# The order of gates, decays and adaLN part 11 in a gated recurrence

### Which function is being tuned?

```python
def rglru_block(h, wy, by, wx, bx, cw, cb, wa, ba, wi, bi, lam, wo, bo):
    bsz, s, _ = h.shape
    y = jax.nn.gelu(h @ wy + by)
    u = causal_depthwise_conv(h @ wx + bx, cw, cb)
    uh = u.reshape(bsz, s, LRU_HEADS, LRU_HEAD_DIM)
    r = jax.nn.sigmoid(jnp.einsum("bshi,hij->bshj", uh, wa) + ba).reshape(bsz, s, D_RNN)
    ig = jax.nn.sigmoid(jnp.einsum("bshi,hij->bshj", uh, wi) + bi).reshape(bsz, s, D_RNN)
    log_a = -LRU_C * r.astype(jnp.float32) * jax.nn.softplus(-lam.astype(jnp.float32))
    a = jnp.exp(log_a)
    mult = jnp.sqrt(-jnp.expm1(2.0 * log_a))
    b_term = mult * (ig * u).astype(jnp.float32)
    _, hs = lax.associative_scan(_lin_combine, (a, b_term), axis=1)
    return (hs.astype(h.dtype) * y) @ wo + bo
```

### What was edited?

The gate products of the four heads go into eight banks, so none waits for a bank. ScalarE does all sixteen sigmoids and then all decays; the sigmoids of the recurrence gate no longer wait for the end of the convolution, and those of the input gate have a semaphore of their own (`ig_ready`). `ada_cols(10)` and `ada_back(10)` move behind the gates. `ada_rows(11)` is split: its first half stands on VectorE between the decay terms and the scans, its second half behind the scans; `ada_cols(11)` stands in the middle of the output projection. On the issuing engine two guessed loads change places.

```diff
             guess(1, 1)
+            sp.wait_ge(gate_mm, HEADS)
+            guess_aside(1, 3, (0, 1))
             sp.wait_ge(ada_used, 2 * 11 + 2)
             guess(1, 0)
-            sp.wait_ge(gate_mm, HEADS)
-            guess_aside(1, 3, (0, 1))
...
-                pool.wait_ge(rg_ready, 4 * (h + 1))
+                pool.wait_ge(ig_ready, 2 * (h + 1))
...
-            ada_back(10)
-
...
-                act.wait_ge(rg_ready, 4 * h + 4)
+                act.wait_ge(rg_ready, 2 * h + 2)
...
-            for h in range(HEADS):
+            def recurrence(h):
                 act.wait_ge(gate_mm, h + 1)
+                for j in range(2):
+                    a.activation(Dd[:, 2 * h + j, :], ps[:, 2 * h, j * T:(j + 1) * T], ACT.Sigmoid,
+                                 bias=pcol(PAR_B["ba"] + 2 * h + j)).then_inc(rg_ready, 1)
+
+            def input_gate(h):
                 act.wait_ge(u_ready, DC)
                 for j in range(2):
-                    n = 2 * h + j
-                    a.activation(Dd[:, n, :], ps[:, 2 * (h % 2), j * T:(j + 1) * T], ACT.Sigmoid,
-                                 bias=pcol(PAR_B["ba"] + n)).then_inc(rg_ready, 1)
-                    a.activation(vflat[:, n, :], ps[:, 2 * (h % 2) + 1, j * T:(j + 1) * T], ACT.Sigmoid,
-                                 bias=pcol(PAR_B["bi"] + n)).then_inc(rg_ready, 1)
-                if h == 1:
-
-                    decay(0)
-                    decay(1)
-            decay(2)
-            decay(3)
-            ada_back(11)
+                    a.activation(vflat[:, 2 * h + j, :], ps[:, 2 * h + 1, j * T:(j + 1) * T], ACT.Sigmoid,
+                                 bias=pcol(PAR_B["bi"] + 2 * h + j)).then_inc(ig_ready, 1)
+
+            recurrence(0)
+            recurrence(1)
+            input_gate(0)
+            input_gate(1)
+            recurrence(2)
+            input_gate(2)
+            recurrence(3)
+            input_gate(3)
+            for h in range(HEADS):
+                decay(h)
+            ada_back(10)
             for h in range(HEADS):
                 act.wait_ge(b2_ready, h + 1)
                 a.activation(H[:, 2 * h:2 * h + 2, :], H[:, 2 * h:2 * h + 2, :], ACT.Sqrt, scale=-1.0).then_inc(b_ready, 1)
+            ada_back(11)
             norm_squares(3)
...
-            def ada_rows(part):
+            def ada_rows(part, halves=(0, 1)):
...
-                dve.wait_ge(ada_used, 2 * part)
+                dve.wait_ge(ada_used, 2 * part + halves[0])
...
-                for h in range(2):
+                for h in halves:
...
-            ada_rows(11)
...
                 dve.wait_ge(b2_ready, h + 1)
+            ada_rows(11, (0,))
             for h in range(HEADS):
...
             dve.wait_ge(hs_ready, DC)
+            ada_rows(11, (1,))
             ada_rows(12)
...
-            ada_cols(10)
             pe.wait_ge(s_wab, 32)
             for h in range(HEADS):
                 pe.wait_ge(u_ready, 2 * h + 2)
                 if h < 2:
                     pe.wait_ge(ux_ready, 4 * h + 4)
-                else:
-                    pe.wait_ge(rg_ready, 4 * (h - 1))
+                elif h == 3:
+                    pe.wait_ge(cols_ready, 10)
...
-                            last = mm(ps[:, 2 * (h % 2) + w, j * T:(j + 1) * T], wab[:, w, h, k, j * P:(j + 1) * P],
+                            last = mm(ps[:, 2 * h + w, j * T:(j + 1) * T], wab[:, w, h, k, j * P:(j + 1) * P],
...
-            ada_cols(11)
+            pe.wait_ge(rg_ready, 2 * HEADS)
+            pe.wait_ge(ig_ready, 2 * HEADS)
+            ada_cols(10)
             pe.wait_ge(s_wo, 16)
-            pe.wait_ge(rg_ready, 4 * HEADS)
-            proj_all(rgw[2], B, hs_ready, 0, o_mm, after=lambda ch: mean_square(3, ch))
+            proj_all(rgw[2], B, hs_ready, 0, o_mm, between=lambda: ada_cols(11), after=lambda ch: mean_square(3, ch))
```

More of the change, by code:

```diff
@@ L273, in trunk @@
         q_mm, q_ready, g_in, g_sig, y_ready = sem("q_mm"), sem("q_ready"), sem("g_in"), sem("g_sig"), sem("y_ready")
+        ig_ready = sem("ig_ready")
         gate_mm, rg_ready, ta_ready, nk_in, nk_exp, nk_ln, nk_ready = (sem(n) for n in (
```

### Where does the old version spend its time?

One profiled execution on the slowest core, in us unless ns is written; L12 is line 12 of the kernel. 1 busy time (PEld: TensorE's weight loads), 2 busy tenths in 40 slices (PEclk: granted clock), 3 DMA queues, 4 the chain that ended last, 5 costly groups with the idle time before them and its releaser, 6 DMA issues.

```text
span 1339.6 us, 18052 instructions
## 1 busy us (share of the span) xinstructions
PE 1000.0 (75%) x6388; PEld 549.9 (41%) x6388; DVE 599.5 (45%) x1006; ACT 363.7 (27%) x406; POOL 58.8 (4%) x83
## 2 busy tenths in 40 slices
PE   6999997847766766786779969776766756656767
PEld 4786774613312312231247858644312212212315
DVE  2683756334334423443442796641344243334334
ACT  2213331232223212332332260213222222223232
POOL 0000200000000000000000630011000000000000
PEclk8899987968968977877899979788788788889989
DMA  9939864999898999989999985719889999999992
GB/s 349 315 148 393 321 255 167 422 382 374 351 422 356 376 423 422 400 330 391 420 416 398 409 330 227 283 70 422 338 332 421 422 422 421 422 421 423 421 421 89
DMA packets 88436, 473.11 MB, mean 353 GB/s; under 512 B 11560, under 2 KB 22344, under 8 KB 41544
## 3 DMA queue, kind: packets, MB, share of 16 engines
q1 hardware_dynamic: 87800, 472.29, 87.3%
q10 hardware_dynamic: 592, 0.23, 0.1%
HBM read 603.57 MB, written 1.05 MB: 451 GB/s over the span
## 4 chain that ended last, share of the span: by engine, by line
PE 43%; DMA 34%; DVE 13%; SPq 4%; issue 3%; ACT 2%; DVEq 1%; ACTq 0%
DMA wbuf<-in_moe_w_down 15%; DMA wbuf<-in_moe_w_up 15%; PE ps L1607 13%; PE ps L1642 8%; PE ps L1424 4%; DVE wbuf L1240 3%; DVE wbuf L1237 3%; PE ps L1437 2%; DMA adabuf<-in_ada_w 2%; PE ps L1584 2%; PE ps L1444 2%; SPq L426 2%; PE ps L1578 2%; SPq L473 1%; DMA wbuf<-in_ada_w 1%
## 5 line engine op out<-in xcount | busy, mean ns | idle before, releaser
L1607 PE MATMUL ps<-wbuf,rowsum 128*32 128x512 f32 x2368 | 355.2, 761 | 233.3 <-DVE wbuf L1240 225.3
L703 ACT ACTIVATE wbuf<-wbuf 128x2048 f32 x102 | 194.6, 1911 | 453.9 <-DMA wbuf<-in_moe_w_up 230.2
L1607 PEld LDWEIGHTS ps<-wbuf,rowsum 128*32 128x32 f32 x2368 | 97.3, 152 | 487.1 <-issue 236.8
L1237 DVE COPY wbuf<-wbuf 128x2048 f32 x102 | 125.0, 1226 | 331.6 <-DMA wbuf<-in_moe_w_up 188.8
L1642 PE MATMUL ps<-wbuf,V 128*32 128x512 f32 x1184 | 146.4, 643 | 40.6 <-DVE wbuf L1240 37.1
L1240 DVE COPY wbuf<-wbuf 128x2048 f32 x102 | 125.2, 1227 | 15.0 <-DVE wbuf L1237 9.7
L1642 PEld LDWEIGHTS ps<-wbuf,V 128*32 128x32 f32 x1184 | 38.0, 117 | 138.3 <-issue 85.6
L1584 PE MATMUL ps<-sg,V 128*128 128x256 f32 x304 | 73.4, 386 | 2.7 <-DVE V L1268 2.7
L1584 PEld LDWEIGHTS ps<-sg,V 128*128 128x128 f32 x304 | 55.3, 191 | 25.2 <-issue 14.8
L1424 PE MATMUL ps<-side,wbuf 128*128 128x256 f32 x256 | 57.6, 390 | 0.8 <-ACT side L621 0.8
L1248 DVE TENSOR_TENSOR V<-V,ps 128x512 f32<-128x512 f32 x19 | 13.1, 688 | 95.3 <-PE ps L1607 95.3
(11 more groups left out here) (331 smaller groups left out, 985.6 us busy)
## 6 DMA issues: line engine op xcount, KB each, us to landing
wbuf<-in_moe_w_gate SPq DMA_DIRECT2D x168, 1024.0 KB
wbuf<-in_moe_w_up SPq DMA_DIRECT2D x152, 1024.0 KB
wbuf<-in_moe_w_down SPq DMA_DIRECT2D x148, 1024.0 KB
adabuf<-in_ada_w SPq DMA_DIRECT2D x18, 2048.0 KB, 12.3
side<-in_moe_w_up SPq DMA_DIRECT2D x16, 1024.0 KB
wbuf<-in_ada_w SPq DMA_DIRECT2D x3, 4096.0 KB, 19.3
wbuf<-in_cm_w SPq DMA_DIRECT2D x8, 1024.0 KB, 12.5
adabuf<-in_fin_ada_w SPq DMA_DIRECT2D x4, 2048.0 KB, 10.3
```

The lines of the kernel that those rows point to most:

```text
L703: a.activation(piece(l, i, ph, PIECE), piece(l, i, ph, own), ACT.Copy).then_inc(m.lane1, 1)
L1237: v.tensor_copy(piece(l, i, ph, 2 * PIECE), piece(l, i, ph, own[0])).then_inc(m.lane23, 1)
L1607: last = mm(ps[SLOTS * j:SLOTS * (j + 1), bank, :], xg[:, SLOTS * j:SLOTS * (j + 1), 4 * h + k], piece(l, i, ph, j * PIECE)[:, k * F:(k + ...
```

### How fast was the old version?

| | us |
|---|---|
| median of 3 runs | 1338.7 |
| lowest, highest | 1335.8, 1345.76 |
| the profiled execution's time | 1341.38 |
| its span | 1339.6 |
| TensorE busy in the span | 1000.0 |
| VectorE busy | 599.5 |
| ScalarE busy | 363.7 |
| GpSimd busy | 58.8 |

### Did it help?

Run time stayed within half a per cent, up by 0.34%.

The kernel became a little slower: the median of 22 runs is 1343.82 us against 1338.59 us in 22 runs of the kernel before, ratio 1.0034, 95% interval 1.0019 to 1.0050. By the ratio that is 4.6 us, with 2.5 to 6.7 inside the interval; the medians are 5.2 us apart, as the ratio is not the quotient of the two medians. The profiled execution took 1340.86 us, its span is 1339.1 us; single executions of the kernel before lie up to 12 us apart, so the two spans alone (1339.6 and 1339.1) say nothing.

What follows compares the result with a forecast made beforehand. One chain through ScalarE, VectorE and TensorE was taken to bound the kernel through the router; ScalarE's gain is spent on VectorE, and 0.2 + 1.9, about 2 us later, gives 1340.5 us, range 1334 to 1347.

Steps and rivals of the forecast that it cites:

- ScalarE is freed of nearly 4 us by fewer table loads and one wait less: ScalarE before the scans: two table returns of 1.28 us each and a 0.91 us wait go; first root near 798, not 801.7.
- VectorE spends it on the first half of part 11's sum: VectorE before the scans: four operations of 1.31 us, about 5 us, fill 797.3 to about 802; scans start as before.
- Part 11's column products inside the output projection hide VectorE's delay, about 2 us in sum: TensorE's output projection: 1.9 us of column products hide most of VectorE's delay from the sum's 5.2 us second half.
- 0.2 + 1.9: Delay up to the router: 0.2 us plus 1.9 us of column products inside the projection, about 2 us later.
- The experts pass 2 us on whole: Behind the router: the delay of about 2 us was expected to pass through the experts undiminished.
- The strongest way to a clearly slower kernel: Guessed weights queue ahead of part 13's transfer, router waits; with longer slow projection clock 1352 us; over 1% slower: chance 0.03.
- The longer slow clock in the projection: TensorE's output projection: slow clock lasts longer, which together with the router's wait for part 13 takes the time to 1352 us.

Runs made afterwards that it cites:

- the second trace of the changed kernel: The changed kernel run once more, unaltered, on the same chip as the run with part 13's weights ahead; 1341.92 us, ratio 1.0029 to the kernel before.

### Why the prediction held, and where its size was off

**The main cause.** The change made the kernel 0.34% slower because half of part 11's weighted sum now stands on VectorE between the decay terms and the scans, where it takes 4.7 us of the critical chain, more than the 3.5 us by which ScalarE was ready sooner, and because part 11's column products now stand inside the output projection, 1.7 us. Put into the kernel before with no other part of the change but the order of two guessed loads, this split of part 11 gave a ratio of 1.0028 (1.0012 to 1.0045), 3.8 us. The new order of gates without the split gave 0.9989 (0.9964 to 1.0013). Putting only the sum back ahead of the decay terms, with all else as changed, gave 0.9981 (0.9957 to 1.0005), and the loss was gone. So the place of the sum is shown by the times. The cost of the column products is shown by the traces at the router (1.7 to 2.0 us); in the times it could not be told from nothing (with the new order of gates and the sum ahead of the decay terms, the median was 1338.34 us with the products inside the projection and 1339.57 us with them ahead of it).

**ScalarE is freed of nearly 4 us by fewer table loads and one wait less: right.** Counted from the convolution's first operation, the roots began at 30.34 us instead of 33.85, 3.5 us sooner, with one load of the exponential table where there had been two, and none to return to the sigmoids. A load is 1.28 us in every row of this case, and the next activation began at once: the root's load at 791.62, the first root at 792.91. The Trainium skill, page "ScalarE: Activation LUTs", section "What ACT_TABLE_LOAD costs", gives 1283 ns for the load and 1380 ns for a drain with it. The rows agree with the load and show no drain: the activation ahead of the load ended at 791.61 and the one behind it began 0.01 us after the load's end.

**VectorE spends it on the first half of part 11's sum: right.** The forecast said that four operations of 1.31 us fill the gap and the scans start 0.2 us later than before; the four took 4.7 us, as the first of them takes only 0.77, and the scans started 0.7 us later (0.7 in the second trace of the changed kernel as well). The first root was there 4 us before VectorE turned to the scans.

**Part 11's column products inside the output projection hide VectorE's delay, about 2 us in sum: right in the trace, in part by luck.** The first product of part 13, which opens the router, came 2.03 us later than before in one trace of the changed kernel and 2.04 in the other. VectorE was ready for the output additions 61.3 us after the convolution's first operation (forecast: 60.8), and the next weight load of TensorE waited 0.3 us. But the terms were not those of the forecast, 0.2 + 1.9: the scans cost 0.7, the column products 1.7, later steps about 0.25, and the projection's first half gave back 0.6 us (15.99 against 16.61), which was no term of the forecast.

**The experts pass 2 us on whole: this is the step whose size was not borne out.** The forecast of the sum was about 2 us; the time rose by 4.6 us (2.5 to 6.7) and by 3.9 us (1.2 to 6.4) in the two comparisons. The traces have 1.8 and 2.2 us at the first expert product, so up to there the 2 us were passed on. From that product to the end of the execution it is 454.9 us in the trace of the kernel before, 457.2 and 455.8 us in the two of the changed kernel, and 455.6 to 456.3 us in the five of the other variants; so in these traces another 2.3 and 1.0 us come behind the first expert product, and the end comes 4.2 and 3.1 us later in all. Whether the change causes them I can't say: the kernel before is here with one trace, the shortest of the eight in this stretch. That stays open. From the opening of the router to the first expert product the same instructions took between 42.9 and 44.3 us in the seven traces where no transfer held them up; kernel before and changed kernel both lie at its upper end (44.2, 44.0 and 44.3), with a granted clock of 0.77 of full speed in the first 15 us in all three. The time lay inside the forecast range all the same.

**The strongest way to a clearly slower kernel, part 13's weights queued behind the expert weights that are guessed ahead of the router's choice: did not happen, but close.** The transfers of part 13 did take twice as long to land, 15.2 us instead of 7.6. The second was issued at 823.6 and was there at about 838.8, while TensorE began the part's products at 837.87 with the first transfer's weights and would reach those of the second near 839.7 (an estimate, half of the 3.64 us that the products took); it waited for neither. With part 13's transfers issued ahead of the guessed weights they landed in 7.9 us, and the median hardly changed (1342.12 against 1341.92 us beside it). The guessed weights then went out 10 us later than in the changed kernel, and the first expert product came no later: 118.5 us after the convolution's first operation against 119.3, with 1.2 us of it from a higher clock in the router; from there to the end it took 456.1 us against 457.2 and 455.8. In a kernel with the new order of gates and without the split the guessed weights were held until 19.2 us behind the start of the output projection, 6 us longer than the change holds them; there TensorE waited 7.2 us for part 13, and the ratio rose from 0.9989 to 1.0051. The longer slow clock in the projection, the other half of that way, did not come either: its first half took 15.99 us, not more than the 16.61 before.

### What carries over to other kernels?

Filler work, which fills an engine's idle time, costs nothing only as long as that engine would have idled. Here the change shortened ScalarE's part of a chain by 3.5 us and in the same stroke moved 4.7 us of VectorE's filler work from an idle stretch into the gap that was to close. When an engine on a chain gets faster, look at which of the other engines' work has to be out of the way by the new, earlier time; with the filler left in place only 1.3 us of the 3.5 came through, as VectorE had become the bound.

A transfer that is moved later takes along all that stands behind it in the same order of issue. How near the next one is to its use can be read from its time to landing; here it came down to about a microsecond of slack (an estimate), and with the guessed weights held 6 us longer still, TensorE waited 7.2 us.

### What did the runs show that was not expected?

- VectorE's 128x1024 float32 scalar-tensor-tensor took 1.29 us alone and 2.18 us beside GpSimd's 128x512 products, and those took 2.2 us beside it; in the changed kernel, where VectorE idles in that stretch, each of them took 1.27 us. With the whole sum of part 11 ahead of the decay terms its eight operations took 13.4 us and would have taken about 10 alone (an estimate, 0.77 + 7 x 1.3).
- The output projection's first half took 15.99 us behind 14.7 us of idle TensorE in the changed kernel, and 16.61 us behind 9.4 us of idle in the kernel before: in this pair the longer idle did not make it slower. The granted clock in its first 8 us was 0.75 of full speed after and 0.68 before, and 1.00 behind them in both. Over the other traces it is not so: 16.96 us behind 15.8 us of idle with the split alone, 15.59 behind 3.0 with the new order of gates alone.
- The 32 products of part 13 took 3.64 us in one trace of the changed kernel and 5.34 us in the other. The granted clock in the 7 us from their start was 1.00 and 0.76.
